# A streamed encoder layer on eight cores: neighbour rows of the convolution on VectorE, and a new order of the weight blocks

### What is the reference?

```python
proj = x @ w_in
c_h, c_b, c_c, dq, dk, dv, mq, gl = jnp.split(proj, IN_SPLITS, axis=-1)
y = conv3(c_c * c_h, conv_w)                    # depthwise, 3 taps along the tokens
out_a = (c_b * y) @ w_conv_out
# 8 heads, two maps of 64 columns each, shared relative bias
p = softmax(q1 k1.T / 8 + bias) - lam * softmax(q2 k2.T / 8 + bias)
out_b = rms_norm(p @ v, subln_g) * (1 - lam_init) @ w_diff_out
# 4 heads of 256 columns against the memory tokens
out_c = softmax(mq @ mk.T / 16) @ mv @ w_mem_out
ga, gb, gc = jnp.split(sigmoid(gl + b_gate), 3, axis=-1)
h = (ga * out_a + gb * out_b + gc * out_c) @ w_o
x = layer_norm(ALPHA * x + h, ln1_g, ln1_b)
f = jnp.square(jax.nn.relu(x @ w_mlp1)) @ w_mlp2
x = layer_norm(ALPHA * x + f, ln2_g, ln2_b)
```

### What does the change do?

- The neighbour rows of the convolution: the 32-column matmuls of the cc and ch blocks go. VectorE multiplies each tile of those chunks by the two neighbour columns of x and adds the products up over the tiles (near, eight operations a chunk); near_sum adds over the partitions with a matrix of ones on four 32-column groups of the array.
- scores: in place of one matmul with a block-diagonal q, two with 64 rows and 64 columns each, on different quarters of the array; the scores and exponentials of two heads stand together in the order.
- turn_p: VectorE scales the probabilities, TensorE transposes them, ScalarE takes one map's columns out and VectorE adds the other's; before, a matmul with a scaled diagonal did both.
- lnrow: the four rows of norm weights go to four row groups and four banks, back to back.
- ORDER and STREAM: cc0, ch0, dq0, cb0, gl0 and gl1 come ahead of dk1; the last of the gate blocks and out0 come ahead of dv and mv. The slots and their number are as before; a cc or ch slot is also held until its near operations are done.

The diff, cut to its core:

```diff
...
-xT 0; dk0 0; xT 1; dk0 1; dq0 0; dq0 1; cc0 0; cc0 1; ch0 0; ch0 1; dk1 0; dk1 1; dq1 0; dq1 1; cc1 0; cc1 1;
-ch1 0; ch1 1; cb0 0; cb0 1; xr 0; xr 1; cb1 0; cb1 1; gl0 0; gl0 1; gl1 0; gl1 1; mq0 0; mq0 1; mq1 0; mq1 1;
-mk0 0; mk1 0; mk0 1; mk1 1; mT 0; gl2 0; gl2 1; dv0 0; dv1 0; dv0 1; dv1 1; gl3 0; gl3 1; mr 0; out0_0 0; out0_0 1;
-out0_1 0; out0_1 1; gl4 0; gl4 1; mv0 0; mv0 1; mv1 0; mv1 1; gl5 0; gl5 1; out1_0 0; out1_0 1; out1_1 0; out1_1 1;
+xT 0; dk0 0; xT 1; dk0 1; cc0 0; cc0 1; ch0 0; ch0 1; dq0 0; dq0 1; cb0 0; cb0 1; gl0 0; gl0 1; gl1 0; gl1 1;
+dk1 0; dk1 1; cc1 0; cc1 1; ch1 0; ch1 1; dq1 0; dq1 1; cb1 0; cb1 1; gl2 0; gl2 1; mq0 0; mq0 1; mq1 0; mq1 1;
+xr 0; xr 1; gl3 0; gl3 1; mk0 0; mk1 0; mk0 1; mk1 1; gl4 0; gl4 1; gl5 0; gl5 1; out0_0 0; out0_0 1; out0_1 0; out0_1 1;
+mT 0; dv0 0; dv1 0; dv0 1; dv1 1; mr 0; mv0 0; mv0 1; mv1 0; mv1 1; out1_0 0; out1_0 1; out1_1 0; out1_1 1;
...
-chunk dk0 0; bias 0; bias 1
-chunk dk0 1; lam; kT 0; kT 1; kT 2; kT 3
+chunk dk0 0; bias 0; bias 1; near cc0 0; near cc0 1
+chunk dk0 1; lam; kT 0; kT 1; kT 2; kT 3; near ch0 0; near ch0 1
+chunk cc0 0
+chunk cc0 1; stage cc0
+chunk ch0 0
+chunk ch0 1; stage ch0
 chunk dq0 0
-chunk dq0 1; stage dq0
-chunk cc0 0; fold dq0; band 0
-chunk cc0 1; stage cc0; scores 0; exp 0; diag 0
-chunk ch0 0; scores 1; exp 1; diag 1; turn_p 0
-chunk ch0 1; stage ch0; scores 2; exp 2; diag 2; turn_p 1; band 1
-chunk dk1 0; conv_turn 0; scores 3; exp 3; diag 3; turn_p 2
-chunk dk1 1; conv 0; turn_p 3; kT 4; kT 5; kT 6; kT 7
+chunk dq0 1; stage dq0; near_sum 0
+chunk cb0 0; fold dq0; conv_turn 0; conv 0; band 0
+chunk cb0 1; stage cb0; scores 0; scores 1; exp 0; exp 1
+chunk gl0 0; fold cb0; scale 0; scale 1; band 1
+chunk gl0 1; stage gl0; turn_p 0; turn_p 1; scores 2; scores 3; exp 2; exp 3
+chunk gl1 0; fold gl0; scale 2; scale 3
+chunk gl1 1; stage gl1; turn_p 2; turn_p 3
+chunk dk1 0; fold gl1; near cc1 0; near cc1 1
+chunk dk1 1; kT 4; kT 5; kT 6; kT 7; near ch1 0; near ch1 1
+chunk cc1 0
+chunk cc1 1; stage cc1
+chunk ch1 0
+chunk ch1 1; stage ch1
 chunk dq1 0
-chunk dq1 1; stage dq1
-chunk cc1 0; fold dq1
-chunk cc1 1; stage cc1; scores 4; exp 4; diag 4
-chunk ch1 0; scores 5; exp 5; diag 5; turn_p 4
-chunk ch1 1; stage ch1; scores 6; exp 6; diag 6; turn_p 5
-chunk cb0 0; conv_turn 1; scores 7; exp 7; diag 7; turn_p 6; conv 1
-chunk cb0 1; stage cb0; turn_p 7
-chunk cb1 0; fold cb0; mix_x 0
-chunk cb1 1; stage cb1; mix_x 1
-chunk gl0 0; fold cb1
-chunk gl0 1; stage gl0; mix_x 2
-chunk gl1 0; fold gl0
-chunk gl1 1; stage gl1; mix_x 3
-chunk mq0 0; fold gl1
-chunk mq0 1; stage mq0; mix_x 4
-chunk mq1 0; fold mq0
-chunk mq1 1; stage mq1; mix_x 5
-chunk mk0 0; fold mq1; z_stage 0 0; mix_x 6
-chunk mk1 0; z_fold 0 0; z_stage 1 0; mix_x 7
-chunk mk0 1; z_fold 1 0; z_stage 0 1
-chunk mk1 1; z_fold 0 1; z_stage 1 1
-chunk gl2 0; z_fold 1 1; m_scores 0
-chunk gl2 1; stage gl2; m_scores 1
-chunk dv0 0; fold gl2; m_turn 0
-chunk dv1 0; m_turn 1; mix_mem 0
-chunk dv0 1; stage dv0; mix_mem 1
-chunk dv1 1; stage dv1; mix_mem 2
-chunk gl3 0; att_turn 0; mix_mem 3
-chunk gl3 1; stage gl3; att_turn 1
-chunk out0_0 0; fold gl3
-chunk out0_0 1; stage out0_0
-chunk out0_1 0; fold out0_0; lnrow 0
-chunk out0_1 1; stage out0_1; lnrow 1
-chunk gl4 0; fold out0_1
-chunk gl4 1; stage gl4; lnrow 2
-chunk mv0 0; fold gl4; lnrow 3
-chunk mv0 1; stage mv0
+chunk dq1 1; stage dq1; near_sum 1
+chunk cb1 0; fold dq1; conv_turn 1; conv 1
+chunk cb1 1; stage cb1; scores 4; scores 5; exp 4; exp 5
+chunk gl2 0; fold cb1; scale 4; scale 5
+chunk gl2 1; stage gl2; turn_p 4; turn_p 5; scores 6; scores 7; exp 6; exp 7
+chunk mq0 0; fold gl2; scale 6; scale 7
+chunk mq0 1; stage mq0; turn_p 6; turn_p 7
+chunk mq1 0; fold mq0; mix_x 0
+chunk mq1 1; stage mq1; mix_x 1
+chunk gl3 0; fold mq1; mix_x 2
+chunk gl3 1; stage gl3; mix_x 3
+chunk mk0 0; fold gl3; mix_x 4
+chunk mk1 0; z_stage 0 0; mix_x 5
+chunk mk0 1; z_fold 0 0; z_stage 1 0; mix_x 6
+chunk mk1 1; z_fold 1 0; z_stage 0 1; mix_x 7
+chunk gl4 0; z_fold 0 1; z_stage 1 1
+chunk gl4 1; stage gl4; z_fold 1 1
+chunk gl5 0; fold gl4
+chunk gl5 1; stage gl5; m_scores 0
+chunk out0_0 0; fold gl5; m_scores 1
+chunk out0_0 1; stage out0_0; m_turn 0
+chunk out0_1 0; fold out0_0; m_turn 1
+chunk out0_1 1; stage out0_1
+chunk dv0 0; fold out0_1; mix_mem 0
+chunk dv1 0; mix_mem 1
+chunk dv0 1; stage dv0; mix_mem 2
+chunk dv1 1; stage dv1; mix_mem 3
+chunk mv0 0; att_turn 0
+chunk mv0 1; stage mv0; att_turn 1
 chunk mv1 0; fold mv0
-chunk mv1 1; stage mv1
-chunk gl5 0; fold mv1
-chunk gl5 1; stage gl5
-chunk out1_0 0; fold gl5
+chunk mv1 1; stage mv1; lnrow 0; lnrow 1; lnrow 2; lnrow 3
...
+    if chunk[0][:2] in ("cc", "ch"):
+        return max(SCHEDULE.index((kind, *chunk)) for kind in ("chunk", "near"))
...
-        es = [at(f"es{i}", F + 2 * i, [P, S], F32) for i in range(3)]
+        es = [at(f"es{i}", kb, [P, S], F32) for i, kb in enumerate((F, F + 2, F + 4, F + 8))]
...
-        q_bd = at("q_bd", G, [P, HEADS, 2 * T], F32)
+        q = at("q", G, [P, HEADS, T], F32)
...
+        near_cc = at("near_cc", B, [P, 2, NB], F32)
+        near_ch = at("near_ch", B + 4, [P, 2, NB], F32)
+        near_sb = at("near_sb", B + 8, [T, NB], F32)
+        near_z = at("near_z", B + 10, [T, NB], F32)
...
-                if step[0] == "chunk":
+                if step[0] in ("chunk", "near"):
                     wait_chunk(sp, *step[1:])
+                    if step[1][:2] in ("cc", "ch"):
+                        sp.wait_ge(near_step, near_count(step[1:]))
...
+            for j in range(4):
+                pool.dma_start(ln_rows[32 * j:32 * j + 2, :], ln_in[:, j * NB:(j + 1) * NB]).then_inc(ln_loaded, 16)
...
-                    act.activation(pT[:, :, i * T:(i + 1) * T], four(bank(s)[:, 0:4 * T]), ACT.Copy).then_inc(bank_free(s), 1)
+                    act.activation(pT[:, :, i * T:(i + 1) * T], maps(bank(s))[:, :, 0, :], ACT.Copy).then_inc(p_half_ready, 1)
...
+                elif kind == "near":
+
+                    name, half = s[1:]
+                    w = raw[SLOT[CHUNK_NO[name, half]]]
+                    p = near_cc if name[:2] == "cc" else near_ch
+                    wait_loaded(dve, (name, half))
+                    if NEAR.index((name, half)) == 0:
+                        dve.wait_ge(xo_loaded, 16)
+                    if half == 0 and name[2] == "1":
+                        wait_turn(dve, ("near_sum", 0))
+                    first = near_count((name, half)) - 2 * KH
+                    for k in range(KH):
+                        for r in range(2):
+                            x_col = xo[:, KH * half + k, T + r:T + r + 1]
+                            if half == 0 and k == 0:
+                                dve.tensor_scalar(p[:, r, :], tile(w, k), x_col, None, ALU.mult).then_inc(near_step, 1)
+                            else:
+                                dve.wait_ge(near_step, first + 2 * k + r - 1)
+                                dve.scalar_tensor_tensor(p[:, r, :], tile(w, k), x_col, p[:, r, :], ALU.mult,
+                                                         ALU.add).then_inc(near_step, 1)
+                elif kind == "near_sum":
+                    dve.wait_ge(near_read, s[1] + 1)
+                    if s[1]:
+                        wait_turn(dve, ("conv_turn", 0))
+                    dve.tensor_tensor(near_z[:], bank(s)[0:T, :], near_sb[:], ALU.mult).then_inc(bank_free(s), 1)
...
+                    dve.tensor_scalar(es[i % 4][:], es[i % 4][:], inv_sum[:, i % 4:i % 4 + 1], signs[:, i % 2:i % 2 + 1],
+                                      ALU.mult, ALU.mult).then_inc(scaled, 1)
+                elif kind == "turn_p":
+                    i = s[1]
+                    dve.wait_ge(p_half_ready, i + 1)
+                    p = pT[:, :, i * T:(i + 1) * T]
+                    dve.tensor_tensor(p, maps(bank(s))[:, :, 1, :], p, ALU.add).then_inc(bank_free(s), 1)
...
-                        conv = kind in ("cc", "ch")
                         mm = column_halves(dst[:, 0:HB], st, [w[:, k * NB + a * HB:k * NB + (a + 1) * HB] for a in range(2)],
-                                           start, stop and not conv)
-                        if conv:
-
-                            ends = xo[:, kk, TH - 32:TH]
-                            for f in range(4):
-                                at_col = k * NB + (0, 2, 1, 3)[f] * P
-                                mm = pe.matmul(dst[32 * f:32 * f + 32, HB:HB + P], ends, w[:, at_col:at_col + P], start=False,
-                                               stop=stop)
+                                           start, stop)
...
-                    for i in range(3):
-                        mm = pe.transpose(t[:, i * P:(i + 1) * P], z_sb[:, i * P:(i + 1) * P], ident)
+                    for i in range(2):
+                        pe.transpose(t[:, i * P:(i + 1) * P], z_sb[:, i * P:(i + 1) * P], ident)
+                    wait_turned(pe, ("near_sum", s[1]))
```

(120 more changed lines are left out.)

10 lines of the change are left out of this document (3 added, 7 removed).

### Where does the old version spend its time?

The page is one execution under the profiler, slowest core; times in us unless marked ns, Lnnn a source line. Parts: engine busy times, 40 slices in busy tenths (PEclk is TensorE's granted clock), DMA queues, the critical chain, the costliest instruction groups (busy, mean ns, idle before and its releaser), DMA issues.

```text
span 357.1 us, 4826 instructions; the slowest of 8 cores (353.7 to 357.1 us)
## 1 busy us (share of the span) xinstructions
PE 326.0 (91%) x2082; PEld 166.3 (47%) x2082; DVE 49.3 (14%) x129; ACT 49.5 (14%) x112; POOL 4.3 (1%) x12
## 2 busy tenths in 40 slices
PE   4999999999999999999999999999977999766662
PEld 2434435454535644544578765466524455223220
DVE  0020134030123300000121110001232000000004
ACT  1000112010112211211211332221110000000000
POOL 1001000000000000000000000000000000000000
PEclk9999999999999999999999999999996999999998
DMA  6999999995799999999699999999999999999980
GB/s 160 278 325 302 277 356 327 342 342 193 196 316 336 347 337 349 338 295 264 218 291 326 347 339 343 348 339 348 341 330 302 337 351 335 350 344 342 345 287 30
DMA packets 16916, 109.54 MB, mean 307 GB/s; under 512 B 1942, under 2 KB 2454, under 8 KB 4222
## 3 DMA queue, kind: packets, MB, share of 16 engines
q1 hardware_dynamic: 16464, 107.89, 91.9%
q0 software_dynamic: 432, 1.35, 1.4%
HBM read 108.95 MB, written 0.28 MB: 306 GB/s over the span
## 4 chain that ended last, share of the span: by engine, by line
PE 72%; DMA 22%; SPq 3%; DVE 2%; issue 1%; DVEq 0%
PE acc L775 32%; DMA raw<-stream 22%; PE part L795 12%; PE part L948 8%; PE acc L886 3%; PE part L775 3%; PE turn L930 2%; PE part L986 2%; PE turn L911 2%; PE turn L965 2%; PE turn L936 2%; PE turn L993 1%; SPq L426 1%; SPq L435 1%; PE turn L917 1%
## 5 line engine op out<-in xcount | busy, mean ns | idle before, releaser
L775 PE MATMUL acc<-raw,xo 128*64 128x256 f32 x512 | 66.7, 389 | 0.0
L795 PE MATMUL part<-raw,raw 128*128 128x512 f32 x128 | 58.3, 615 | 5.2 <-DMA raw<-stream 5.1
L775 PEld LDWEIGHTS acc<-raw,xo 128*64 128x64 f32 x512 | 32.2, 136 | 25.6 <-issue 14.1
L795 PEld LDWEIGHTS part<-raw,raw 128*128 128x128 f32 x128 | 24.9, 198 | 35.6 <-issue 35.3
L775 PE MATMUL acc<-raw,x 128*64 128x256 f32 x256 | 32.4, 406 | 6.7 <-DMA raw<-stream 6.0
L775 PE MATMUL part<-raw,h 128*64 128x512 f32 x128 | 30.6, 601 | 8.3 <-DMA raw<-stream 8.3
L948 PE MATMUL part<-pT,raw 128*128 128x512 f32 x64 | 29.3, 600 | 0.0
L775 PEld LDWEIGHTS acc<-raw,x 128*64 128x64 f32 x256 | 19.2, 146 | 21.7 <-DMA raw<-stream 10.0
L775 PEld LDWEIGHTS part<-raw,h 128*64 128x64 f32 x128 | 8.2, 136 | 22.3 <-DMA raw<-stream 12.1
L948 PEld LDWEIGHTS part<-pT,raw 128*128 128x128 f32 x64 | 11.5, 190 | 13.4 <-issue 13.4
L886 PE MATMUL acc<-raw,xo 128*32 128x128 f32 x256 | 13.6, 285 | 0.0
(11 more groups left out here) (119 smaller groups left out, 219.4 us busy)
## 6 DMA issues: line engine op xcount, KB each, us to landing
raw<-stream SPq DMA_DIRECT2D x99, 1024.0 KB, 18.9
raw<-stream SPq DMA_DIRECT2D x8, 256.0 KB, 6.7
band<-bias_rows POOLq DMA_DIRECT2D x2, 512.0 KB, 15.3
raw<-stream SPq DMA_DIRECT2D x2, 512.0 KB, 31.8
xo<-xo SPq DMA_DIRECT2D x1, 264.0 KB, 12.2
rows<-x_rows POOLq DMA_DIRECT2D x1, 256.0 KB, 7.8
out<-rows SPq DMA_DIRECT2D x2, 128.0 KB, 2.0
table_sb<-table SPq DMA_DIRECT2D x1, 185.0 KB, 10.2
```

The costliest lines, as they stand in the source:

```text
L775: mm = pe.matmul(dst[a * T:(a + 1) * T], stationary[a], moving[a], start=start, stop=stop)
L795: mm = pe.matmul(part[f][:], w[:, cols], tile(raw[SLOT[CHUNK_NO["xT", half]]], k), start=half == 0 and k == 0, stop=half == 1 and k == KH - 1)
```

### What were the times without the change?

| what | before |
|---|---|
| time, median of 3 | 360.14 us (359.34 to 361.03) |
| the profiled execution | 359.33 us |
| its span, slowest of 8 cores | 357.1 us (cores 353.7 to 357.1) |
| PE busy | 326.0 us (91%) |
| DVE busy, ACT busy | 49.3 us (14%), 49.5 us (14%) |
| moved by DMA | 109.54 MB, mean 307 GB/s |
| chain that ended last | PE 72%, DMA 22% |

### What was expected?

The weight stream was taken as the final limit, with TensorE's saving paying only through its pauses. Of 19 us of pauses 17 would vanish and the 11 us tail stay: 360.1 - 17 = 343 us, range 337 to 351.

### Faster or slower?

The edit saved 3.8% of the run time.

The changed kernel takes 346.63 us (median of 4 runs, 344.55 to 348.58) against 360.44 us before (4 runs): ratio 0.962, 95% interval 0.955 to 0.969, so 13.8 us less. The profiled execution took 345.83 us; its span is 343.9 us.

What follows compares the result with a forecast made beforehand.

Steps and rivals of the forecast that it cites:

- TensorE sets the chain up to 277 us and the stream behind it: Whole kernel: TensorE carries the chain until about 277 us, then the weight stream to 346 us, in pieces of 31.22 and 34.54 us.
- 14 cheap chunks: New order: 14 cheap chunks ahead of dk1 and the long mix_x stretch later, with slots still in hand; no separate size.
- my first theory behind it: Theory A of the order-alone run: the order keeps the stream from pausing, about 347 us, ratio 0.955 to 0.975.
- 13.79 us for two: Stream pause at 80 to 100 us, 209 GB/s: the dk1 chunks were said to hold TensorE 13.79 us for two.
- about 14 us: TensorE's total saving: neighbour matmuls, turns and norm rows less near_sums, all before the stream becomes the limit.
- The neighbour matmuls at 11.5 us: TensorE, cc and ch chunks: 8 chunks, 4 tiles, 0.36 us each fall away, 11.5 us.
- The turns of the probabilities: TensorE, turning the probabilities: estimated 2 us less work.
- the four norm rows: TensorE, rows of norm weights: estimated 3 us less work.
- the two near_sums: TensorE, new sums over the partitions: 3 us of added work, subtracted from the saving.
- 64 operations of 0.69 us: VectorE, neighbour rows: 44 us gained, 5.5 us a chunk; near_sum holding TensorE 1 to 3 us should be absorbed by prefetched chunks.
- the feared way to 364 us: Rival: 5.5 us VectorE passes delay near_sum, fold and slots; pauses stay, TensorE waits, about 364 us; slower overall given 0.04.
- 19 us of pauses: Stream after 40 us: 98.8 MB at 344 GB/s need 287 us against 306; 17 of the 19 us expected to go.

### Why was the prediction right, and where it was off?

**What set the time.** The main cause is that TensorE gives the slots of the weight stream back earlier because it has less to do: 326.0 us busy before, 306.9 after. The stream had paused twice (209 GB/s at 80 to 100 us, 249 at 160 to 180) while TensorE was busy without a gap and SyncE waited for its matmuls, up to 15.5 us at a time, before it could issue the next chunk; after the change both stretches carry 344 and 346 GB/s, TensorE's part of the chain ends 12 us earlier (at 265.2 instead of 277.4 us), the stream's last part is as long as before, and the time falls by 13.8 us. On one chip the kernel before took 374.3 us, the new order alone 373.3, the new order with the neighbour rows moved to VectorE 364.2, and the whole change 359.1 us: 14 of 15 us come with the operations. These times are those of the slowest core, and on its die, at a clock of 0.87 to 0.90, TensorE carries the chain of the changed kernel to the last matmul. On the other die, at 0.91 to 0.93, the order gave 3.7 us, the neighbour rows 9.5 and the smaller operations 5.5. That it is TensorE's pace which makes the pauses shows in the changed kernel itself on that chip: on cores with a clock of 0.81 to 0.91 in most stretches it pauses again (209 to 221 GB/s at 180 to 200 us), with the same program and the same order.

**The limit was named rightly.** The prediction said that TensorE sets the chain up to 277 us and the stream behind it, and that a cut in TensorE pays only through the stream's pauses. With a further 21 us of TensorE's work left out, cores at a clock of 0.95 had a median span of 343.1 us, as with VectorE's work left out instead (343.5): once the pauses are gone, nothing more is to be had there. This holds at a high clock only. On the other die of that chip, at 0.85, the same 21 us of work brought 16.5 us (348.1 for 364.6): there TensorE was the limit to the end, a case that the prediction didn't have.

**The order was credited with too much.** The prediction put beside the lighter TensorE that 14 cheap chunks stand ahead of dk1 and the long mix_x comes later with slots in hand, and my first theory behind it made the order the cause. The order alone gave ratios of 0.997 and 0.987 on two chips. It only moved the pauses, to 188 GB/s at 100 to 120 us and 254 at 180 to 200. It is not without worth: on four cores at a clock of 0.97 the median span fell from 362.1 to 355.6 us, while the changed kernel without most of VectorE's work had 343.5 there. Why it gave 6.5 us on these cores and 1.4 to 3.7 us on the dies of the other chip stays open. What the order also does is give VectorE's near operations a place: with the new operations in the old order, among the scores, TensorE was busy for 13.2 of 20 us in one stretch and the kernel took 394.2 us beside 385.2 for the one before. How much of that a better placing would save wasn't tried.

**Two readings behind this step were wrong.** The prediction says that the dk1 chunks hold TensorE for 13.79 us for two; it is 13.79 us for each, from 60.37 and from 76.18 us on in the chain of the kernel before:

```profile
60.37 13.79 PE part L795 x32
76.18 13.79 PE part L795 x32
```

And of the 14 chunks ahead of dk1 only twelve are cheap (six in the order before); the other two are those of dk0, of the same size as dk1's. Neither number entered the sum.

**TensorE's saving was put too low, without effect.** The sum had about 14 us; the busy time fell by 19.1 us. The neighbour matmuls at 11.5 us fit. Short were above all the scores, which I had given nothing of their own: the group of all eight heads fell from 8.8 to 5.1 us of busy time. The turns of the probabilities fell from 8.1 to 4.4 us (I had 2 us less), the four norm rows from 4.5 to 1.1 us (3 us less); the two near_sums cost 1.9 and 1.1 us, the 3 us allowed. Together that is 19.4 us. That the 14 us would be enough to end the pauses was assumed in the prediction and not worked out, so this part of the forecast had luck: with the neighbour rows alone, a pause of 234 GB/s was left on a core whose mean clock was 0.93, and at a clock of 0.87 even the whole change left pauses. The Trainium skill, "TensorEngine Tiling (Array Packing)", Key Properties, says that different tiles of the array can run their weight loads and matmuls in parallel. The trace agrees: four matmuls of 64 rows and 64 columns, two heads, took 1.02 us where nothing held them up, and one 128-row matmul for one head had taken 1.05 us. Because the stream sets the end, the 5 us more became waiting: TensorE is idle for 37.0 us of the span, and was for 31.1 us before.

**VectorE's work was absorbed, as said.** The prediction had 64 operations of 0.69 us, 44 us, with 1 to 3 us of TensorE's waiting at each near_sum. They took 741 ns where a product is added to the sum and 0.47 us for a plain one; as neighbours in the queue overlap, the 64 were busy for 41 us. VectorE's busy time rose by 44.8 us in all, the scaling and adding of the probabilities included, and the second near_sum held TensorE for 1.02 us. With 56 of the 64 left out, cores at a clock of 0.96 had a median span of 343.5 us, where the two dies of the changed kernel have 342.8 and 340.6 us on another chip: no gain is seen. So the feared way to 364 us didn't open in the new order; in the old one it did (394.2 beside 385.2 us).

**The term that was mis-sized is the stream's rate.** The sum divided the 98.8 MB behind the first 40 us by 344 GB/s, the rate of one good stretch, and got 287 us and 19 us of pauses. The 20 us stretches of the changed kernel between 40 and 320 us carry 318 to 346 GB/s, on the mean 337.5, at a DMA share of 0.96 to 1.01 throughout. 98.8 MB at 337.5 GB/s are 292.7 us, which ends the stream at 332.7 us; the chain has it at 333.2. So 13 us of pauses were to be had and not 19, which gives 347 instead of 343 us. That mean was known only afterwards, but the kernel before had nearly the same: its 13 stretches with a share of 0.98 or more between 40 and 340 us have a mean of 335 GB/s, which makes 295 us, 11 us of pauses and 349 us. The Trainium skill, "HBM Reference", Specifications (TRN2), gives about 358 GB/s for a core whose neighbour streams too; here the best 20 us stretch of any core had 350 GB/s and the mean was 337.5, so that figure would have been further off as a divisor.

### What carries over to other kernels?

Where a stream through a fixed number of slots is the last limit, look for the stretches in which its rate falls, and ask whose pace gives the slots back; as long as the stream stays the last limit, work taken from that engine is worth the pauses it ends and nothing beyond. At a lower granted clock the engine itself can be the limit to the end, so look at the clock of each core before reading a gain. A new order alone moved such pauses and didn't end them here, for 1 to 7 us of some 15 to 19, but work moved to an idle engine needs an order in which nothing urgent queues behind it. Divide the bytes by the mean rate of all stretches at full DMA share, not by the best one.

### What did the runs show of the hardware?

- With the DMA share at 0.96 to 1.01, stretches of 20 us carried between 318 and 346 GB/s in the changed kernel: a full share doesn't mean one rate.
- Adding a product into a 128x512 fp32 tile in SBUF, both inputs in SBUF, took VectorE 741 ns from start to end; the single 128x512 operation of this kind that the estimate rested on, with one input in PSUM, took 691 ns. Back to back, 28 of them were busy for 18.7 us, 0.67 us each.
- Scores of two heads as four matmuls on the four quarters took as long (1.02 us) as one head's block-diagonal matmul (1.05 us).
- The same program lost its even stream with the clock: where TensorE was granted 1.00 in nearly every stretch the eight cores of the changed kernel carried 318 to 348 GB/s from 40 to 320 us, and on cores granted 0.81 to 0.91 in most it fell to 209 to 221 GB/s in one stretch of 20 us.
- A low granted clock stood beside gaps in TensorE's work and without them. In the kernel whose near operations stood among the scores it was 0.83 in the stretch with TensorE busy for 13.2 of 20 us, and 1.00 from 140 to 280 us, with at most half a us idle in each stretch. In the kernel with the order alone it was 0.81 on core 0 at 160 to 180 us, with TensorE busy throughout.
